# Score products as pairs of 64-row tiles, key projection as pairs of 64-feature tiles

**Profile.** How to read it: one execution, slowest core, us unless ns; L and a number is a source line. 1 busy time by engine, 2 the same in 40 slices (tenths; PEclk the granted TensorE clock), 3 DMA queues, 4 the chain that set the end, 5 groups by cost and what they waited for, 6 DMA issues and landing times.

```text
span 523.1 us, 8216 instructions; the slowest of 8 cores (518.6 to 523.1 us)
## 1 busy us (share of the span) xinstructions
PE 486.4 (93%) x3505; PEld 403.9 (77%) x3505; DVE 192.2 (37%) x496; ACT 129.4 (25%) x306; POOL 23.0 (4%) x16
## 2 busy tenths in 40 slices
PE   2599999999999999999999999999979999999991
PEld 1356796666666688888877888887969999999981
DVE  1111510529972000131146776763373112221243
ACT  1111540133170200110125444452032111111122
POOL 2000000137000000000000000000000000000000
PEclk9999999999999999999999999999979999999997
DMA  8999989630090301102009444330717898989902
GB/s 234 327 295 325 343 250 322 197 127 0 0 306 16 112 0 30 51 2 80 1 8 326 179 163 140 118 147 1 249 75 253 297 283 299 296 294 293 301 27 41
DMA packets 13573, 89.02 MB, mean 170 GB/s; under 512 B 1696, under 2 KB 2864, under 8 KB 3296
## 3 DMA queue, kind: packets, MB, share of 16 engines
q1 hardware_dynamic: 12672, 81.32, 47.1%
q0 software_dynamic: 864, 7.17, 4.2%
HBM read 87.10 MB, written 1.38 MB: 169 GB/s over the span
## 4 chain that ended last, share of the span: by engine, by line
PE 88%; DMA 6%; ACT 2%; DVE 2%; SPq 0%; issue 0%; DVEq 0%; ACTq 0%
PE ps L1165 16%; PE ps L1064 16%; PE ps L1308 16%; PE ps L1318 8%; PE ps L1020 5%; PE ps L1140 4%; DMA area_k<-in_w_x 3%; PE ps L1289 3%; PE ps L1066 3%; DMA ada_ring<-in_w_ada 2%; PE ps L1185 2%; PE ps L1233 2%; PE ps L1206 2%; PE ps L1189 2%; PE ps L1002 2%; PE ps L1210 1%
## 5 line engine op out<-in xcount | busy, mean ns | idle before, releaser
L1165 PE MATMUL ps<-ring,area_h 128*128 128x256 f32 (+1 forms) x384 | 86.5, 383 | 1.1 <-ACT area_k L834 1.1
L1308 PE MATMUL ps<-area_k,ring 128*128 128x131 f32 (+1 forms) x704 | 84.2, 280 | 2.9 <-DVE area_k L743 2.9
L1064 PE MATMUL ps<-area_h,ring 128*128 128x342 f32 x288 | 85.4, 453 | 0.1
L1308 PEld LDWEIGHTS ps<-area_k,ring 128*128 128x128 f32 x704 | 82.5, 195 | 3.8 <-issue 3.8
L1165 PEld LDWEIGHTS ps<-ring,area_h 128*128 128x128 f32 x384 | 71.9, 190 | 13.8 <-issue 1.9
L1064 PEld LDWEIGHTS ps<-area_h,ring 128*128 128x128 f32 x288 | 53.8, 189 | 28.9 <-issue 1.6
L1318 PE MATMUL ps<-area_h,ring 128*128 128x129 f32 x352 | 40.9, 275 | 0.0
L1318 PEld LDWEIGHTS ps<-area_h,ring 128*128 128x128 f32 x352 | 40.1, 192 | 0.0
L1020 PE MATMUL ps<-area_h,area_k 128*128 128x342 f32 x96 | 31.9, 485 | 6.2 <-DMA area_k<-in_w_x 5.0
L756 DVE TENSOR_SCALAR area_p<-area_v,vec 128x131 f32<-128x131 f32 x22 | 6.3, 289 | 79.3 <-ACT area_v L965 79.3
L1020 PEld LDWEIGHTS ps<-area_h,area_k 128*128 128x128 f32 x96 | 18.8, 203 | 17.6 <-issue 5.3
(11 more groups left out here) (245 smaller groups left out, 588.0 us busy)
## 6 DMA issues: line engine op xcount, KB each, us to landing
ring<-in_w_up SPq DMA_DIRECT2D x22, 1024.0 KB, 6.7
ada_ring<-in_w_ada SPq DMA_DIRECT2D x12, 1024.0 KB, 12.4
area_h<-in_w_ada SPq DMA_DIRECT2D x12, 1024.0 KB, 6.0
ring<-in_w_down SPq DMA_DIRECT2D x11, 1024.0 KB, 6.6
area_h<-in_x SPq DMA_DIRECT2D x4, 1026.0 KB, 15.3
ring<-in_w_out SPq DMA_DIRECT2D x4, 1024.0 KB, 6.3
ring<-in_w_q SPq DMA_DIRECT2D x3, 1024.0 KB, 18.8
ring<-in_w_k SPq DMA_DIRECT2D x3, 1024.0 KB, 13.4
```

The lines of the kernel that those rows point to most:

```text
L1064: last = mm(ps[:, b + c, 0:CH], w[:, k, half:half + P], hT[:, k, c * CH:c * CH + CH], start=k == 0, stop=k == KT - 1)
L1165: last = mm(ps[:, n % 6, 0:v_cols(u)], hT[:, k, t * P:t * P + P], w[:, k], start=k == 0, stop=k == KT - 1)
L1308: last = mm(ps[:, 3 + p % 4, at:at + n], w[:, k, j * P:j * P + P], h2[:, k, first:first + n], start=k == 0, stop=k == KT - 1)
```

**Old kernel.**

- median of the timed runs: 525.83 us
- the profiled execution's own time: 524.91 us
- its span on the slowest core: 523.1 us
- TensorE (matmul) busy: 486.4 us, 93%
- TensorE weight load busy: 403.9 us, 77%
- VectorE busy: 192.2 us, 37%
- ScalarE busy: 129.4 us, 25%
- TensorE's share of the chain that ended last: 88%
- TensorE busy from 300 to 350 us: 50.00 of 50 us
- VectorE and ScalarE busy from 300 to 350 us: 35.30 us and 25.93 us

**Computes.**

```python
k = h @ w_in[k columns]                               # (tokens, 12, 64), also an output
s = einsum('bqhd,bkhd->bhqk', q, k) * 64 ** -0.5      # forgetting heads: + decay, mask, softmax, @ v
z = einsum('bqhd,bkhd->bhqk', q, k) * 64 ** -0.5      # stick-breaking heads: mask, logs, cumulative sums, exp, @ v
```

**Change tried.** The keys of one head now lie in two halves of the partitions: rows 0 to 63 hold tokens 0 to 512, rows 64 to 127 tokens 512 to 1024, with 513 columns for each head (`HK`). The key projection writes them by pairs of products with 64 output features; each pair has the same weights and two token ranges. Eight products of 342 or 171 columns replace three of 342 in each step. The queries are copied to both halves of the partitions, unmasked, by four ScalarE copies of 131 columns in place of two of 130. A score product contracts over 64 rows, and tiles n and n + 4 of a head follow each other, one in each half of the rows. Tile 3 waits until tile 5, which shares its PSUM bank, is done. Both masks come after all eight products. The key output leaves from 64 partitions.

```diff
-        qz = sb("qz", [P, 2 * H, NQ])
+        qd = sb("qd", [P, 2 * H, NO])
...
+        keys = area_k[:].rearrange("p (h n) -> p h n", h=2 * H)
...
-            g.memset(qz[:], 0.0).then_inc(q_zero, 1)
...
-            g.dma_start(o["k"], kT[:, :, SEQ - P:SMP + 1]).then_inc(kept, 16)
+            g.dma_start(o["k"], keys[HD:P, :, HK - 1 - P:HK]).then_inc(kept, 16)
...
                     for h in range(2):
-                        rows = head_rows(h)
-                        last = a.activation(qz[rows, 2 * t + h], banks[rows, 0, 0:NQ], ACT.Copy, scale=SCALE)
+                        for half in range(2):
+                            last = a.activation(qd[head_rows(half), 2 * t + h], banks[head_rows(h), 0, 0:NO], ACT.Copy, scale=SCALE)
...
                     if kind == "k":
-                        for c in range(3):
-                            last = mm(ps[:, b + c, 0:CH], w[:, k, half:half + P], hT[:, k, c * CH:c * CH + CH], start=k == 0, stop=k == KT - 1)
+                        for h, at, cols in ((0, 0, CH), (0, CH, HK - CH), (1, 0, HK - CH), (1, HK - CH, CH)):
+                            bank, off = divmod(h * HK + at, CH)
+                            for j in range(2):
+                                last = mm(ps[j * HD:j * HD + HD, b + bank, off:off + cols], w[:, k, half + h * HD:half + h * HD + HD],
+                                          hT[:, k, j * (HK - 1) + at:j * (HK - 1) + at + cols], start=k == 0 and off == 0, stop=k == KT - 1, skip_group_check=True)
...
-                for t in range(TT):
-                    if kind == "f" and s >= 2 and t == TT - 2:
+                for n in range(TT // 2):
+                    if kind == "f" and s >= 2 and n + TT // 2 == TT - 2:
                         pe.wait_ge(shifted, s // 2)
-                    last = mm(score(s, t), kT[:, tile, t * P:t * P + P], qz[:, head], start=t % 3 == 0, stop=True, skip_group_check=True)
-                    if t >= TT - 2:
-                        last = mm(score(s, t), ident_b[:], mask_b[:, (2 if kind == "s" else 0) + t - TT + 2], start=False, stop=True, skip_group_check=True)
+                    for half, t in enumerate((n, n + TT // 2)):
+                        if t == TT // 2 - 1:
+                            pe.wait_ge(row_tile, s + 1)
+                        last = mm(score(s, t), keys[head_rows(half), head, n * P:n * P + P], qd[head_rows(half), head, 0:NQ],
+                                  start=t in (0, 4, 6), stop=True, skip_group_check=True)
+                        if t == TT // 2 + 1:
+                            last.then_inc(row_tile, 1)
+                for t in range(TT - 2, TT):
+                    last = mm(score(s, t), ident_b[:], mask_b[:, (2 if kind == "s" else 0) + t - TT + 2], start=False, stop=True, skip_group_check=True)
                 last.then_inc(qk_mm, 1)
```

More of the change, by code:

```diff
@@ L23 @@
 CH = NT // 3
+HK = NT // 2
 NO = NQ + 1
@@ L157, in hybrid_core @@
         d_sp = sb("d_sp", [P, NPG, H])
-        d_qk = sb("d_qk", [P, WT, 2])
+        d_qk = sb("d_qk", [P, H])
         d_h = sb("d_h", [P, 8, H])
@@ L207, in hybrid_core @@
         h_dve, h_act = sem("h_dve"), sem("h_act")
-        q_zero, proj_mm, proj_out = sem("q_zero"), sem("proj_mm"), sem("proj_out")
+        proj_mm, proj_out = sem("proj_mm"), sem("proj_out")
         conv_ready, lam_exp, lam_ready, log_a, a_ready, root_in, root_ready, lru_done = [
@@ L212, in hybrid_core @@
         f_clip, f_log, f_sum, f_mm, f_ready = [sem(n) for n in ("f_clip", "f_log", "f_sum", "f_mm", "f_ready")]
+        row_tile = sem("row_tile")
         qk_mm, mid_mm, pv_mm, tr_mm = [sem(n) for n in ("qk_mm", "mid_mm", "pv_mm", "tr_mm")]
@@ L537, in sample @@
                     step(v.tensor_tensor(d_run[:, 0], d_later[:, 0, 0], lf_pages[:, 0], ALU.add))
-                    k_own = kT[:, 0:WT, SMP]
-                    v.tensor_tensor(d_qk[0:HD, :, 0], q_smp[0:HD, 0:WT], k_own[0:HD], ALU.mult)
-                    step(v.tensor_tensor(d_qk[HD:P, :, 1], q_smp[HD:P, 0:WT], k_own[HD:P], ALU.mult))
+                    step(v.tensor_tensor(d_qk[HD:P], qd[HD:P, 0:H, NQ], keys[HD:P, 0:H, HK - 1], ALU.mult))
                     dve.sem_inc(d_later_ready, 1)
@@ L827, in _ @@
                     ada_copy(u)
-                if kind == "q" and t == 0:
-                    act.wait_ge(q_zero, 1)
                 act.wait_ge(*proj_done(n))
@@ L1094, in sample @@
                     mm(DEC[:, 0:NPG * H], ident, flat(d_later[:, 0]), start=False, stop=True)
-                    mm(DEC[:, 48:48 + H], ones, d_qk[:].rearrange("p t a -> p (t a)"), start=True, stop=True).then_inc(d_sum_mm, 1)
+                    mm(DEC[:, 48:48 + H], ones, d_qk[:], start=True, stop=True).then_inc(d_sum_mm, 1)
                 if n == 1:
@@ L1134, in scores @@
                     pe.wait_ge(v_dve, TT * 3 // 2 - 2 * (1 - s))
-                tile = (WT if kind == "s" else 0) + h // 2
                 head = (H if kind == "s" else 0) + h
-                for t in range(TT):
-                    if kind == "f" and s >= 2 and t == TT - 2:
+                for n in range(TT // 2):
+                    if kind == "f" and s >= 2 and n + TT // 2 == TT - 2:
                         pe.wait_ge(shifted, s // 2)
-                    last = mm(score(s, t), kT[:, tile, t * P:t * P + P], qz[:, head], start=t % 3 == 0, stop=True, skip_group_check=True)
-                    if t >= TT - 2:
-                        last = mm(score(s, t), ident_b[:], mask_b[:, (2 if kind == "s" else 0) + t - TT + 2], start=False, stop=True, skip_group_check=True)
+                    for half, t in enumerate((n, n + TT // 2)):
[7 more added lines that the diff above has]
+                    last = mm(score(s, t), ident_b[:], mask_b[:, (2 if kind == "s" else 0) + t - TT + 2], start=False, stop=True, skip_group_check=True)
                 last.then_inc(qk_mm, 1)
@@ L1349, in build_program @@
     o = {name: nc.dram_tensor("o_" + name, shape, F32, kind="ExternalOutput").ap()
-         for name, shape in (("y", [P, KT, NY]), ("k", [P, 2 * WT, P + 1]), ("v", [P, 2 * W]), ("small", [P, NOUT]))}
+         for name, shape in (("y", [P, KT, NY]), ("k", [HD, 2 * H, P + 1]), ("v", [P, 2 * W]), ("small", [P, NOUT]))}
     hybrid_core(nc, i, o)
```

**After the run.** Change in run time: -0.71%.

The changed kernel takes 522.91 us in the median against 526.66 us of the kernel before on the same chip; the ratio is 0.9929 (95% interval 0.9914 to 0.9944), which is 3.0 to 4.5 us less.

What follows compares the result with a forecast made beforehand. TensorE was taken to set the time in key projection and head loop. 525.8 - 4 (scores) + 1.5 (waits) + 1.5 (key projection) = 524.8 us, called 524.5 for work hidden at pair ends; range 517 to 531 us.

Steps and rivals of the forecast that it cites:

- the net of the head loop: Scores in the head loop: about 4 us saved by overlapping row halves, less near 1.5 us of new waits.
- Stick-breaking heads: Scores of six such heads and the first forgetting head: 0.6 us less per head, about 4 us in all.
- the two masks: End of a head's scores: both masks, now in a row after the products, take 0.3 us.
- The wait inside a head: Among a head's score products: a new wait of 0.1 to 0.2 us per head, near 1.5 us in all.
- Forgetting heads: Scores of the last five: little gain; tile 6, now sixth, waits some 0.4 us for VectorE's shift of the previous head.
- Key projection: Key stage, 48 steps: the same columns stream in pairs, but 171-column pairs cost more; about 1.5 us more.
- a pair of 171 columns: Key steps: 148 ns if scaled from 342 columns, more by the 130-column pair's 140 ns; 155 ns was used.
- The feared stall between unequal pairs: Key steps: unequal column pairs stall each other for 5 us or more; part of a 533 us case; over 2% slower 0.08.

**Why the prediction was right, and which terms were mis-sized.**

**The main cause.** The changed kernel is 0.71% faster (interval 0.56% to 0.86%), about 3.8 us, because the two halves of the rows work side by side: a head's 16 score records on 64 rows took 1.23 us in pairs. With all pairs but one undone by the order of the products alone they took 1.88 us, the head loop went from 95.3 back to 100.9 us (100.8 us in the kernel before), and the kernel took 527.4 and 528.5 us, as long as the kernel before or a little longer. A stick-breaking head with its masks took 2.07 us before, 1.30 us in pairs and 1.93 us with the pairs undone, so the overlap is at least 0.63 of the 0.77 us. The loop gives 5.5 us, and 1.45 us of it is lost again in the key projection.

**Direction, time and range.** The forecast was 524.5 us, 1.3 us under the 525.8 us known then, with a range of 517 to 531 us. Measured were 522.9 us against 526.7 us for the kernel before. The direction and the range held; the gain is nearly three times the forecast one, because the net of the head loop was put at 2.5 us (4 us saved, 1.5 us of new waits) and is 5.5 us. The time came out within 1.6 us of the forecast because all terms are small beside the kernel, not because the loop was sized well.

**Stick-breaking heads: right mechanism, saving too small.** The forecast took the value products, which already overlapped by halves of the columns, as the price for halves of the rows: 1.1 us for 16 records. Measured were 1.23 us with the wait inside the head included. But the two masks were charged 0.3 us, and the next work begins 0.13 us after the first of them starts (323.44 to 323.57 us). A stick-breaking head of the steady loop saves 0.77 us and not 0.6 us. Over the six stick-breaking heads and the first forgetting head, each read from the two timelines, this makes 5.1 us where the forecast had 4.

**The wait inside a head: the term that failed most.** The wait of tile 3 for tile 5, which writes the same PSUM bank from the other half of the rows, was charged 0.1 to 0.2 us a head, 1.5 us in all, on top. Eight records take 0.72 us in a forgetting head, of which 0.27 us is the last record's own length, so another eight would bring 16 to 1.17 us; a stick-breaking head takes 1.23 us. The wait costs near 0.06 us, an estimate from these rows (0.1 us in the heads where 16 records take 1.28 us), and no run leaves it out. It is part of the 1.23 us, and so of the saving, so that the charge of 1.5 us on top had no place in the sum.

**Forgetting heads: right cause, two details off.** The forecast said that the last five give little, since tile 6 waits for VectorE's shift of the head before. Four of them take 2.03 us against 2.06 us, with 0.41 us of standing in each. But TensorE stands ahead of the fifth product, tile 2, and not ahead of the sixth, since the kernel asks for the shift before that pair. And the forecast had tile 6 come about when the shift ended in the kernel before; by its rows it came some 0.35 us later (an estimate: 14 evenly spaced records from 326.63 us, the shift's end at 327.71 us). With 1.5 us of modulation work moved ahead of these scores the waits vanished, and the loop fell by a further 2.0 us to 93.3 us. So in these four heads it was this wait that took up the gain, and not the chain of logarithms and sums behind it. The first of the five shows no such stand, but the product behind its masks waited 0.8 us for that chain, where it waited 0.4 us before.

**Key projection: right size, wrong reason.** The forecast was 1.5 us more, on the ground that a pair of 171 columns would cost 155 ns, more than the 148 ns that half of a pair of 342 takes. The 155 ns was a choice that no row gave, and the step's own figures make 1.3 us of it (7 ns, four pairs of records, 48 steps). Measured were 1.45 us more, but a pair of 171 columns costs no more than its share: 16 steps took 27.98 us in pairs and 27.91 us in full products. With the key pairs alone put into the kernel before, the stage took 98.66 us against 97.18 us. The extra time stands where key products border on products of another shape: 0.2 us for each turn of the modulation in the first key tile, 0.8 us in four, and most of the rest in the parts with the query sums and gate products. So the agreement in size, 1.5 against 1.45 us, is luck. The feared stall between unequal pairs, 5 us or more, did not come.

The Trainium skill, page "TensorEngine Tiling (Array Packing)", says under "Tiling Modes", in "Key Properties", that different tiles can load weights and multiply in parallel, and that changing the tiling mode drains the engine. The first agrees with these traces: 1.23 us for 16 paired records against 1.88 us with one pair left. The second fits them, 2.42 us against 2.19 us for a key step and a turn when their shapes differ, though no run here tells a drain from another cost of that border.

**What to carry to other kernels.**

Halving the contraction was worth next to nothing by itself here; it paid when two halves followed each other in program order, so look at the order of the products before counting on the factor. Neighbours here also wrote different PSUM banks, and the one wait between tiles of a shared bank was cheap; no run lets two row halves write one bank at the same time. Before pricing a shorter product, look at what its last tile waits for: here the saved time turned into a wait for VectorE in four forgetting heads, and moving independent work in front of it brought it back. Where products of different shape alternate, count a cost for each border (here 0.2 us for a turn between two key steps), and keep products of one shape together.

**What was not expected of the hardware.**

Two halves of the array cost almost exactly one full product: 16 key steps in pairs, 256 records in the trace, took 27.98 us, and 96 full records 27.91 us in the kernel before, so neither the count of records nor the narrower weights showed. Unpaired products on half of the rows were hardly cheaper than full ones, 24.4 us for 192 records against 25.8 us. What the pairs cost lay almost only around other products. At the 32-column modulation products it did not show: from the step ahead of them to the step behind 2.89 us (89.45 to 92.34) in pairs against 2.91 us (90.20 to 93.11) in full products. There the shape changes in both kernels, so this says that pairs are no dearer at such a border, and not that the border is free.
